# Streaming encoder layer: the 16 left-over tokens of each output half as one 128x128 block

## The chip, the cores and the metric

One core of a Trainium2 chip runs the whole layer. The metric is the device time of one execution in microseconds (us), lower is better; the kernel before takes 793.34 us (median of three runs).

## The reference

One layer over 16 meta and 1024 prompt tokens, and over 32 sample tokens, all of width 1024: RMSNorm, an input projection, an RG-LRU group and a Conformer group, and at the end, where the change lies, the output projection of the two branches with a norm and the residual:

```python
y = jnp.einsum('btm,md->btd', jnp.concatenate([y_r, y_c], axis=-1), w_out.astype(x.dtype))
return x + rms_norm(y, post_g), rg_buf_new, rg_h_new, cv_buf_new
```

Meta tokens are dropped from the output, so 1056 tokens of 1024 channels leave the layer, in two output tensors (1024 prompt tokens and 32 sample tokens).

## The kernel before

Everything up to the output projection works with channels on the partitions and tokens along the free axis. The output projection is a 2x2 block product done with seven half-size products in place of eight (PRODUCTS, L156). Its two column halves are the first and second 528 tokens (TH = 528). STEPS = 28 steps s of eight contraction tiles each; a step makes one 128-channel tile for 528 tokens. From step FINAL = 12 on, each step finishes one channel tile e of one half h: steps 12 to 19 the first half, 20 to 27 the second. The last two steps (26 and 27) are each cut in two chunks of tokens (CHUNK_A, 272 tokens, then CHUNK_B, 256).

Each engine has its own instruction stream, written out by hand, and they meet in semaphores.

TensorE runs the matmuls of the steps (L956 to L958, three products of high and low parts for full precision). In the step after a finished channel tile it transposes this tile to tokens on partitions (turn_half, L1234): four 128x128 transposes (L1245) and one of the last 16 columns (L1246), as 528 = 4 x 128 + 16. For the chunks, turn_tiles (L1248, rows of L1251) does the same, called from turn_6a, sums_turn_7a and turn_6b. sums (L1254, rows of L1256) adds the squares over the channels with a matmul against a constant column; its output has one column per token tile.

ScalarE casts each step's weight block (L1761), squares (L1834) and scales (L1836) the finished tile, and copies the transposed columns back from PSUM (place_half: L1792 for the 4 x 128 tokens, L1793 for the 16; place_a: L1796, L1797). roots (L1800) takes the square root of the mean squares: for whole tiles at L1803, for the 16 rows at L1805.

VectorE adds each product into c_out (L2188 to L2200, in the chunks L2260), makes the low part of the weights (L2165) and of the operands (L2169), adds up the squares (L2209, L2266), takes the reciprocals (rstd, L2214 and L2216), and makes the output (y_out, L2228): c_out times the reciprocal plus the residual, one token tile at a time, 1024 channels per row. At the end it also copies the last transposed channel tile from PSUM (L2287).

OUT_TILES (L213) lists the token tiles in three groups: five of the first half (the last has 16 tokens), then tiles 2 to 4 of the second half (the last has 16 tokens), then tiles 0 and 1 of the second half. VectorE makes the tiles of the first group between the steps, those of the second after the chunks A, those of the third at the very end, each in two halves of 512 channels.

SP (SyncE) issues all loads and stores of this stage in one order of program: weight blocks (load_out, L656), in front of one of them the residual rows of the first group (load_residual, L689), after step 23 those of the other groups, and then the stores in the order of OUT_TILES (L707; L713 for the last group, four stores of 128 rows x 512 channels). Each store first waits for y_ready of its tile. A tile that holds prompt and sample tokens takes two DMAs. The 16-token tiles take one load and one store each, 16 rows of 1024 channels. The program ends when all stores have landed.

Of the kernel before, what the change touches and what calls it, by code (L numbers as in the profile page):

```python
# [29 lines left out]
P = 128  # L30
# [169 lines left out]
def b_sums(p):  # L200
# [12 lines left out]
OUT_TILES = [[(0, P), (P, P), (2 * P, P), (3 * P, P), (4 * P, 16)],  # L213
             [(TH + 2 * P, P), (TH + 3 * P, P), (TH + 4 * P, 16)], [(TH, P), (TH + P, P)]]
# [3 lines left out]
def build(nc, x_prompt, x_sample, state_rg_h, state_rg_conv, state_cv_conv, meta_tokens, pre_norm_g,  # L218
# [158 lines left out]
    with ctx:  # L377
# [114 lines left out]
        ss_root = sem("ss_root")  # L492
        ss_rs = sem("ss_rs")
# [37 lines left out]
        def _(sp):  # L531
# [421 lines left out]
        def _(pe):  # L953
# [280 lines left out]
            def turn_half(s):  # L1234
# [13 lines left out]
            def turn_tiles(j, src, bank):  # L1248

                for i, (c0, rows) in enumerate(OUT_TILES[j]):  # L1250
                    mm = pe.transpose(ps[0:rows, bank, i * P:(i + 1) * P], src[:, i * P:i * P + rows], ident[:, :])  # L1251
                mm.then_inc(o_turned, 1)

            def sums(j, src, fst, last):  # L1254
                for i, (c0, rows) in enumerate(OUT_TILES[j]):
                    mm = pe.matmul(ps[0:rows, 7, i:i + 1], src[:, i * P:i * P + rows], mean_w[:, 0:1],  # L1256
# [4 lines left out]
            for s in range(PAIRED):  # L1261
# [3 lines left out]
                for k in range(KT):  # L1265
# [24 lines left out]
            def turn_6a():  # L1290
                pe.wait_ge(o_scaled, half + 1)
                pe.wait_ge(o_placed, half)
                turn_tiles(1, c_a[0], 4)

            def sums_6a():
                pe.wait_ge(o_ssq, half + 1)
                pe.wait_ge(ss_root, 5)
                sums(1, ssq[1][:, CHUNK_A[0]:TH], True, False)

            def sums_turn_7a():  # L1300
                pe.wait_ge(last_sqd, 1)
                sums(1, last_sq[1], False, True)
                pe.wait_ge(o_scaled, half + 2)
                turn_tiles(1, c_a[1], 6)

            def turn_6b():
                pe.wait_ge(o_scaled, half + 3)
                pe.wait_ge(o_placed, half + 1)
                turn_tiles(2, c_b, 4)

            def sums_6b():
                pe.wait_ge(o_ssq, half + 2)
                pe.wait_ge(ss_root, 5 + 3)
# [11 lines left out]
            turn_tiles(2, o_last, 5)  # L1325
# [5 lines left out]
        def _(act):  # L1331
# [455 lines left out]

            def place_half(f, e, h):
# [3 lines left out]
                A(c_half(e, h)[:, 0:4 * P], ps[:, 4, 0:4 * P], ACT.Copy)  # L1792
                A(o_small[h][:, e // 4, e % 4 * P:(e % 4 + 1) * P], ps[0:16, 5, 0:P], ACT.Copy).then_inc(o_placed, 1)  # L1793

            def place_a(e, bank):
                A(c_half(e, 1)[:, 2 * P:4 * P], ps[:, bank, 0:2 * P], ACT.Copy)  # L1796
                A(o_small[1][:, e // 4, e % 4 * P:(e % 4 + 1) * P], ps[0:16, bank, 2 * P:3 * P], ACT.Copy)\  # L1797
                    .then_inc(o_placed, 1)

            def roots(j):  # L1800
                act.wait_ge(ss_done, j + 1)
                n, whole = TILE_BASE[j], sum(rows == P for c0, rows in OUT_TILES[j])
                A(rs_o[:, 0, n:n + whole], ps[:, 7, 0:whole], ACT.Sqrt, bias=eps_col[:, :]).then_inc(ss_root, whole)  # L1803
                if j < 2:
# [515 lines left out]
```

## Time and profile before

| | us |
|---|---|
| median of three runs | 793.34 (792.53 to 793.53) |
| the profiled execution, its own time | 792.69 |
| its span in the profile | 790.9 |
| TensorE matmul busy | 778.8 (98% of the span) |
| VectorE busy | 643.0 (81%) |
| ScalarE busy | 421.9 (53%) |
| GpSimd busy | 360.2 (46%) |

The profile is one execution. Its span is the time between the first and the last recorded instruction or transfer, and the execution's own time is 1.8 us longer. Starts below are in us from the start of the span. TensorE's granted clock was full over nearly the whole span (mean 0.996).

### The profile page before, as it was taken

How to read it: one execution, taken by the hardware profiler on the slowest of the kernel's cores; microseconds unless marked ns; L12 is line 12 of the kernel's file. 1: busy time of each engine (PE TensorE's matmuls, PEld its weight loads, DVE VectorE, ACT ScalarE, POOL GpSimd, SP SyncE). 2: the span in 40 equal slices, each digit the busy share in tenths (PEclk: the TensorE clock that was granted, in tenths of full speed). 3: DMA queues.
4: the chain of work that ended last, by engine and by line, in shares of the span. 5: the costliest groups of instructions: out<-in, count | busy, mean ns of one | idle time of the engine just before them, and what ended most of it. 6: DMA issues, size and time to landing. Idle time of an engine off the chain costs nothing. (4 is left out here: it accounts for less than half of the span.)

```text
span 790.9 us, 12758 instructions
## 1 busy us (share of the span) xinstructions
PE 778.8 (98%) x5200; PEld 763.8 (97%) x5200; DVE 643.0 (81%) x562; ACT 421.9 (53%) x663; POOL 360.2 (46%) x220
## 2 busy tenths in 40 slices
PE   8999999999999999999999999999999999999996
PEld 6999999999999999999999999999999999999995
DVE  6789999999998976986995997984237986798674
ACT  6621366356347448348249369963505434576652
POOL 5423536538547557556556755000014982492000
PEclk9999999999999999999999999999999999999998
DMA  8411232272572661551521220325259232535363
GB/s 276 97 55 54 81 108 80 86 181 83 131 186 56 158 168 57 149 132 53 107 81 39 68 81 27 111 55 161 81 171 303 83 108 81 160 107 148 98 216 114
DMA packets 101164, 90.76 MB, mean 115 GB/s; under 512 B 3179, under 2 KB 85099, under 8 KB 101122
## 3 DMA queue, kind: packets, MB, share of 16 engines
q1 hardware_dynamic: 93792, 72.30, 29.4%
q0 software_dynamic: 7328, 17.90, 10.3%
q8 instruction: 26, 0.43, 0.2%
q14 instruction: 16, 0.13, 0.1%
q10 hardware_dynamic: 2, 0.00, 0.0%
HBM read 76.94 MB, written 30.03 MB: 135 GB/s over the span
## 5 line engine op out<-in xcount | busy, mean ns | idle before, releaser
L956 PE MATMUL ps<-act_hi,w_hi 128*128 128x352 f32 (+5 forms) x1392 | 445.5, 320 | 0.2
L958 PE MATMUL ps<-act_hi,w_lo 128*128 128x352 f32 (+5 forms) x1392 | 439.9, 316 | 0.0
L957 PE MATMUL ps<-act_lo,w_hi 128*128 128x352 f32 (+4 forms) x1328 | 422.0, 318 | 0.0
L1969 DVE SCALAR_TENSOR_TENSOR ps<-cv_in,par_cv,ps 128x1086 f32<-128x1086 f32 x232 | 313.8, 1353 | 7.8
L956 PEld LDWEIGHTS ps<-act_hi,w_hi 128*128 128x128 f32 x1392 | 261.8, 188 | 5.2 <-issue 4.3
L958 PEld LDWEIGHTS ps<-act_hi,w_lo 128*128 128x128 f32 x1392 | 262.2, 188 | 0.0
L957 PEld LDWEIGHTS ps<-act_lo,w_hi 128*128 128x128 f32 x1328 | 250.0, 188 | 0.2
L739 POOL TENSOR_TENSOR w_lo<-wstage,w_hi 128x1024 fp32r<-128x1024 f32 x40 | 97.3, 2441 | 69.6 <-ACT w_hi L1340 69.4
L957 PE MATMUL ps<-act_hi,w_hi 128*128 128x264 f32 (+2 forms) x256 | 73.1, 285 | 0.0
L1340 ACT ACTIVATE w_hi<-wstage 128x1024 fp32r<-128x1024 f32 x46 | 47.6, 1052 | 23.8 <-PE ps L958 16.9
L956 PE MATMUL ps<-act_lo,w_hi 128*128 128x264 f32 x192 | 55.5, 289 | 0.0
L958 PE MATMUL ps<-act_lo,w_lo 128*128 128x264 f32 x192 | 54.7, 285 | 0.0
L760 POOL TENSOR_TENSOR rg_xl<-rg_x,rg_xh 128x1080 fp32r<-128x1080 f32 x8 | 20.2, 2528 | 67.1 <-DVE rg_xh L2145 40.7
L957 PEld LDWEIGHTS ps<-act_hi,w_hi 128*128 128x128 f32 x256 | 48.2, 188 | 0.0
L783 POOL TENSOR_TENSOR y_rg<-rb,y_rg 128x1024 f32<-128x1024 f32 x7 | 16.8, 2401 | 60.8 <-DVE rb L2014 60.8
L1498 ACT ACTIVATE ra<-ps,par_rg 64x360 f32<-64x360 f32 x48 | 26.7, 557 | 32.8 <-PE ps L995 32.0
L2001 DVE SCALAR_TENSOR_TENSOR rg_x<-rg_in,par_rg,rg_x 128x1080 f32<-128x1080 f32 x21 | 38.6, 1837 | 0.9 <-ACT rg_x L1479 0.4
L745 POOL TENSOR_SCALAR tanh_g<-tanh_g 128x1072 f32<-128x1072 f32 x7 | 20.5, 2930 | 37.8 <-ACT tanh_g L1576 28.9
L1967 DVE TENSOR_SCALAR ps<-cv_in,par_cv 128x1086 f32<-128x1086 f32 x8 | 11.3, 1412 | 32.1 <-POOL cv_in L753 31.8
L956 PEld LDWEIGHTS ps<-act_lo,w_hi 128*128 128x128 f32 x192 | 36.2, 189 | 0.2
L958 PEld LDWEIGHTS ps<-act_lo,w_lo 128*128 128x128 f32 x192 | 36.3, 189 | 0.0
L753 POOL TENSOR_TENSOR cv_in<-tanh_g,cv_in 128x1040 f32<-128x1040 f32 (+1 forms) x14 | 15.7, 1144 | 40.8 <-ACT cv_in L1431 40.8
(246 smaller groups left out, 1000.1 us busy)
## 6 DMA issues: line engine op xcount, KB each, us to landing
wstage<-in_w_in SPq DMA_DIRECT2D x40, 512.0 KB, 3.9
w_sums<-in_w_out POOLq DMA_DIRECT2D x16, 1024.0 KB, 8.4
silu_spill<-silu_gc SPq DMA_DIRECT2D x8, 528.0 KB, 2.7
yr_spill<-y_rg SPq DMA_DIRECT2D x8, 528.0 KB, 4.8
silu_l<-silu_spill SPq DMA_DIRECT2D x8, 528.0 KB, 3.6
yr<-yr_spill SPq DMA_DIRECT2D x2, 2112.0 KB, 10.6
wstage<-in_cv_w_pw SPq DMA_DIRECT2D x8, 512.0 KB, 4.7
wstage<-w_sums SPq DMA_DIRECT2D x8, 512.0 KB, 5.6
```

Source lines behind the costliest of these rows:

```text
L739: TT(WLO[slot], wstage[:, stage], WHI[slot], ALU.subtract).then_inc(w_los, 1)
L745: pool.tensor_scalar(tanh_g[:, :], tanh_g[:, :], 1.0, None, ALU.add).then_inc(one_added, 1)
L753: TT(cv_in[:, b, lo:hi], src, cv_in[:, b, lo:hi], ALU.mult).then_inc(glu_done, 1)
L760: TT(rg_xl[:, :], rg_x[:, :], rg_xh[:, :], ALU.subtract).then_inc(rgxl, 1)
L783: TT(y_rg[:, 0:SEQ], rb[:, META:META + SEQ], y_rg[:, 0:SEQ], ALU.mult).then_inc(y_done, 1)
L956: pe.matmul(out, wh, xh, start=start, stop=False)
L957: pe.matmul(out, wh, xl, start=False, stop=False)
L958: return pe.matmul(out, wl, xh, start=False, stop=stop)
L1340: A(WHI[slot], wstage[:, stage], ACT.Copy).then_inc(w_his, 1)
L1498: A(ra[own, cols], ps[own, bank, 0:R_CH], ACT.Tanh, scale=0.5, bias=par_rg[own, b, Q_BA:Q_BA + 1])
L1969: STT(out=acc, in0=src, scalar=w, in1=acc, op0=ALU.mult, op1=ALU.add).then_inc(taps, 1)
L2001: STT(out=rg_x[:, :], in0=rg_in[:, k:k + R_LEN], scalar=par_rg[:, b, P_RW + k:P_RW + k + 1], in1=rg_x[:, :], op0=ALU.mult, op1=ALU.add).th ...
```

## The change

The 16 left-over tokens of a half are no longer transposed channel tile by channel tile. Once all eight channel tiles of the half are scaled, ScalarE gathers their 16 columns each into one 128x128 block (channels on partitions; column e x 16 + n is token n of channel tile e), and TensorE transposes the block once. Partition e x 16 + n then holds the 128 channels of tile e of token n. The squares of the 16 tokens are spread eight times, so that the sums come out on all 128 partitions; root, reciprocal and y_out then work on 128x128 elements instead of 16x1024. The residual of these tokens is loaded in the same form, eight DMAs of 16 rows x 128 channels, and they are stored by eight. Besides, the last copy of VectorE (L2287) moves to ScalarE, ahead of its last root.

```diff
+REST = TH - 4 * P
...
-    o_small = [yr[0:16, 2:4, 0:512], yr[0:16, 4:6, 0:512]]
-    X_HOME = [yr[:, 2 * i:2 * i + 2, TH:TH + 512] for i in range(4)] + [yr[0:16, 6:8, 0:512]]
+    o_rest = [yr[:, 2, 0:P], yr[:, 4, 0:P]]
+    c_rest = [yr[:, 2, P:2 * P], yr[:, 4, P:2 * P]]
+    sq_rest = [yr[:, 2, 2 * P:3 * P], yr[:, 4, 2 * P:3 * P]]
+    last_sq_rest = yr[:, 4, 3 * P:4 * P]
+    X_HOME = [yr[:, 2 * i:2 * i + 2, TH:TH + 512] for i in range(4)] + [yr[:, 6, 0:P]]
...
-    X_HOME[7] = act_x[0:16, 12, 0:D].rearrange("p (a n) -> p a n", a=2)
+    X_HOME[7] = act_x[:, 12, 0:P]
...
             def load_residual(j):
                 for i, (c0, rows) in enumerate(OUT_TILES[j]):
+                    if rows < P:
+                        [(r, src, r0, m)] = token_rows(xp_v, xs_v, c0, rows)
+                        for e in range(KT):
+                            sp.dma_start(X_HOME[TILE_BASE[j] + i][e * REST:(e + 1) * REST],
+                                         src[r0:r0 + m, e * P:(e + 1) * P]).then_inc(xr_loaded[j], 16)
+                        continue
...
                         sp.wait_ge(y_ready, n + 1)
+                        if rows < P:
+                            [(r, dst, r0, m)] = token_rows(y_prompt[0], y_sample[0], c0, rows)
+                            for e in range(KT):
+                                sp.dma_start(dst[r0:r0 + m, e * P:(e + 1) * P],
+                                             X_HOME[n][e * REST:(e + 1) * REST]).then_inc(y_stored, 16)
+                                stores += 1
+                            continue
...
                 row = c_half(e, h)
+                if f == KT - 1:
+                    turn_rest(0, ps[:, 5, 0:P])
                 for i in range(4):
-                    pe.transpose(ps[:, 4, i * P:(i + 1) * P], row[:, i * P:(i + 1) * P], ident[:, :])
-                pe.transpose(ps[0:16, 5, 0:P], row[:, 4 * P:TH], ident[:, :]).then_inc(o_turned, 1)
+                    mm = pe.transpose(ps[:, 4, i * P:(i + 1) * P], row[:, i * P:(i + 1) * P], ident[:, :])
+                mm.then_inc(o_turned, 1)
+
+            def turn_rest(h, out):
+
+                pe.wait_ge(rest_set, h + 1)
+                pe.transpose(out, c_rest[h], ident[:, :])
+
+            def turn_tiles(src, bank):
+
+                for i in range(2):
+                    mm = pe.transpose(ps[:, bank, i * P:(i + 1) * P], src[:, i * P:(i + 1) * P], ident[:, :])
+                mm.then_inc(o_turned, 1)
+
+            def sums(j, src, fst, last, rest=None):
                 for i, (c0, rows) in enumerate(OUT_TILES[j]):
-                    mm = pe.matmul(ps[0:rows, 7, i:i + 1], src[:, i * P:i * P + rows], mean_w[:, 0:1],
+                    col = src[:, i * P:(i + 1) * P] if rows == P else rest
+                    mm = pe.matmul(ps[:, 7, i:i + 1], col, mean_w[:, 0:1],
                                    start=fst and i == 0, stop=last, skip_group_check=True)
...
                         pe.wait_ge(o_ssq, KT)
-                        sums(0, ssq[0], True, True)
+                        pe.wait_ge(rest_sqd, 1)
+                        sums(0, ssq[0], True, True, sq_rest[0])
...
             def sums_turn_7a():
                 pe.wait_ge(last_sqd, 1)
-                sums(1, last_sq[1], False, True)
+                pe.wait_ge(last_rest_sqd, 1)
+                sums(1, last_sq[1], False, True, last_sq_rest)
                 pe.wait_ge(o_scaled, half + 2)
-                turn_tiles(1, c_a[1], 6)
+                turn_rest(1, ps[:, 6, 2 * P:3 * P])
+                turn_tiles(c_a[1], 6)
...
+            def gather_rest(h, scaled):
+
+                act.wait_ge(o_scaled, scaled)
+                if h == 0:
+                    act.wait_ge(b_low, 4 * KT)
+                A(c_rest[h].rearrange("p (e n) -> p e n", e=KT), c_out[:, 0:KT, h * TH + 4 * P:(h + 1) * TH], ACT.Copy)\
+                    .then_inc(rest_set, 1)
...
-                A(c_half(e, h)[:, 0:4 * P], ps[:, 4, 0:4 * P], ACT.Copy)
-                A(o_small[h][:, e // 4, e % 4 * P:(e % 4 + 1) * P], ps[0:16, 5, 0:P], ACT.Copy).then_inc(o_placed, 1)
+                if f == KT - 1:
+                    A(o_rest[0], ps[:, 5, 0:P], ACT.Copy)
+                A(c_half(e, h)[:, 0:4 * P], ps[:, 4, 0:4 * P], ACT.Copy).then_inc(o_placed, 1)
...
                     A(c_half(e, h), c_half(e, h), ACT.Copy, scale=par[:, e, P_PG:P_PG + 1]).then_inc(o_scaled, 1)
+                    if f == KT - 1:
+                        gather_rest(0, KT)
...
             square_scale(KT - 1, *CHUNK_A, last_sq[1], last_sqd, 2)
+            gather_rest(1, half + 2)
+            A(last_sq_rest.rearrange("p (e n) -> p e n", e=KT), per_tile(last_sq[1][:, 2 * P:2 * P + REST]), ACT.Copy)\
+                .then_inc(last_rest_sqd, 1)
...
             A(last_sq[2], c_half(KT - 1, 1)[:, 0:CHUNK_B[1]], ACT.Square).then_inc(last_sqd, 1)
+            act.wait_ge(o_turned, half + 4)
+            act.wait_ge(last_sqd, 2)
+            A(c_half(KT - 1, 1)[:, 0:2 * P], ps[:, 5, 0:2 * P], ACT.Copy).then_inc(o_placed, 1)
             roots(2)
...
+            def rest_squares(h):
+
+                dve.wait_ge(o_ssq, (KT, half + 1)[h])
...
+                dve.tensor_copy(sq_rest[h].rearrange("p (e n) -> p e n", e=KT),
+                                ssq[h][:, 4 * P:TH].unsqueeze(1).broadcast_to([P, KT, REST])).then_inc(rest_sqd, 1)
...
                 if rows < P:
-                    o = o_small[min(j, 1)]
+                    x, o = X_HOME[n], o_rest[j]
...
             y_out(1, 1)
             y_out(1, 2)
-            dve.wait_ge(o_turned, half + 4)
-            dve.wait_ge(last_sqd, 2)
-            dve.tensor_copy(c_half(KT - 1, 1)[:, 0:2 * P], ps[:, 5, 0:2 * P]).then_inc(o_placed, 1)
             rstd(2)
```

rest_squares(0) stands behind the squares of step 19, rest_squares(1) behind those of chunk A of step 26. place_a changes as place_half does, with the rest placed for the last channel tile alone. roots and rstd lose their separate 16-row instructions. The place in PSUM of a transposed rest and the semaphores rest_set, rest_sqd and last_rest_sqd are new.

## Rows read from the trace of the kernel before

**Rows 1.** Page, part 1: busy us, share of the span, instructions.

```profile
PE 778.8 (98%) x5200; PEld 763.8 (97%) x5200; DVE 643.0 (81%) x562; ACT 421.9 (53%) x663; POOL 360.2 (46%) x220
```

**Rows 2.** Timeline of ScalarE: start us, us, what, idle before and its releaser.

```profile
676.30 1.06 ACT L1761 ACTIVATE w_hi<-stage 128x1024 fp32r<-128x1024 f32 x1 [3.25 <-PE ps L958]
...
682.18 1.06 ACT L1761 ACTIVATE w_hi<-wstage 128x1024 fp32r<-128x1024 f32 x1 [3.26 <-PE ps L958]
...
720.69 1.06 ACT L1761 ACTIVATE w_hi<-stage 128x1024 fp32r<-128x1024 f32 x1 [0.79 <-PE ps L958]
...
727.10 1.06 ACT L1761 ACTIVATE w_hi<-wstage 128x1024 fp32r<-128x1024 f32 x1 [0.78 <-PE ps L958]
```

**Rows 3.** Timeline of TensorE's weight loads at one small transpose.

```profile
745.55 0.09 PEld L1246 LDWEIGHTS ps<-ident,c_out 128*16 128x16 f32 x1
745.66 0.19 PEld L956 LDWEIGHTS ps<-act_lo,w_hi 128*128 128x128 f32 x1
```

**Rows 4.** TensorE: the small transposes by shape, and the only stall at a transpose.

```profile
L1246 PE MATMUL ps<-ident,c_out 128*16 128x128 f32 x14 | 3.8, 273 | 0.0
...
769.16 0.66 PE L1245 MATMUL ps<-ident,c_out 128*128 128x128 f32 x4 [0.22 <-ACT c_out L1836]
```

**Rows 5.** Timeline of VectorE from TensorE's last product to the end.

```profile
781.99 0.48 DVE L2280 SCALAR_TENSOR_TENSOR act_x<-ps,par,act_x 128x256 f32<-128x256 f32 x1 [0.33 <-PE ps L958]
...
782.71 1.28 DVE L2228 SCALAR_TENSOR_TENSOR act_x<-c_out,rs_o,act_x 128x1024 f32<-128x1024 f32 x1
783.91 1.27 DVE L2228 SCALAR_TENSOR_TENSOR act_x<-yr,rs_o,act_x 16x1024 f32<-16x1024 f32 x1
785.11 0.41 DVE L2287 COPY c_out<-ps 128x256 f32<-128x256 f32 x1
785.44 0.14 DVE L2214 RECIPROCAL rs_o<-rs_o 128x2 f32<-128x2 f32 x1
785.62 2.74 DVE L2228 SCALAR_TENSOR_TENSOR act_x<-c_out,rs_o,act_x 128x512 f32<-128x512 f32 x4
```

**Rows 6.** Timelines of ScalarE and of TensorE in the same stretch.

```profile
784.01 0.26 ACT L1803 ACTIVATE rs_o<-ps,eps_col 128x2 f32<-128x2 f32 x1 [0.76 <-PE ps L1256]
...
783.30 0.60 PE L1256 MATMUL ps<-mean_w,act_x 128*128 128x1 f32 x4 [0.34 <-ACT act_x L1870]
```

**Rows 7.** Timeline of SP's queue: start of an issue, how long it took.

```profile
784.02 0.34 SPq L707 DMA_DIRECT2D out<-act_x  x1
784.41 0.43 SPq L707 DMA_DIRECT2D out<-act_x  x1
785.20 0.60 SPq L707 DMA_DIRECT2D out<-act_x  x1
...
786.40 2.32 SPq L713 DMA_DIRECT2D out<-act_x  x4
```

**Rows 8.** Windows of the end (DMA share and GB/s come last); issue to landing.

```profile
787.80:788.50 0.70, 0.00 (x0) 0.00 (x0) 0.56 (x1) 0.00 (x0) 0.00 (x0) 0.50 1.02 395
...
out<-act_x SPq DMA_DIRECT2D x4, 256.0 KB, 2.0
```

**Rows 9.** Timelines of ScalarE and of TensorE around the sums of the second group.

```profile
774.98 0.52 ACT L1856 ACTIVATE c_out<-c_out,par 128x272 f32<-128x272 f32 x1
...
776.63 0.63 PE L1256 MATMUL ps<-mean_w,act_x 128*128 128x1 f32 x6
```

**Rows 10.** Timeline of VectorE: its idle time behind step 19.

```profile
733.46 0.70 DVE L2196 TENSOR_TENSOR c_out<-c_out,ps 128x528 f32<-128x528 f32 x1 [1.73 <-PE ps L958]
```

**Rows 11.** SP's queue: first and last two of six loads in a row; a lone store.

```profile
753.86 0.82 SPq L689 DMA_DIRECT2D act_x<-in_x_prompt  x2
...
755.65 0.90 SPq L689 DMA_DIRECT2D act_x<-in_x_prompt  x2
...
770.92 0.64 SPq L707 DMA_DIRECT2D out<-yr  x1
```

**Rows 12.** SP's queue: the weight loads behind the first residual loads.

```profile
729.53 6.78 SPq L656 DMA_DIRECT2D wstage<-w_sums  x2
```

More of the change, by code:

```diff
@@ L492, in build @@
         ss_root = sem("ss_root")
+        rest_set = sem("rest_set")
+        rest_sqd = sem("rest_sqd")
+        last_rest_sqd = sem("last_rest_sqd")
         ss_rs = sem("ss_rs")
@@ L1791, in place_half @@
                     act.wait_ge(b_low, 4 * KT)
-                A(c_half(e, h)[:, 0:4 * P], ps[:, 4, 0:4 * P], ACT.Copy)
-                A(o_small[h][:, e // 4, e % 4 * P:(e % 4 + 1) * P], ps[0:16, 5, 0:P], ACT.Copy).then_inc(o_placed, 1)
+                if f == KT - 1:
+                    A(o_rest[0], ps[:, 5, 0:P], ACT.Copy)
+                A(c_half(e, h)[:, 0:4 * P], ps[:, 4, 0:4 * P], ACT.Copy).then_inc(o_placed, 1)
             def place_a(e, bank):
-                A(c_half(e, 1)[:, 2 * P:4 * P], ps[:, bank, 0:2 * P], ACT.Copy)
-                A(o_small[1][:, e // 4, e % 4 * P:(e % 4 + 1) * P], ps[0:16, bank, 2 * P:3 * P], ACT.Copy)\
-                    .then_inc(o_placed, 1)
+                if e == KT - 1:
+                    A(o_rest[1], ps[:, bank, 2 * P:3 * P], ACT.Copy)
+                A(c_half(e, 1)[:, 2 * P:4 * P], ps[:, bank, 0:2 * P], ACT.Copy).then_inc(o_placed, 1)
             def roots(j):
                 act.wait_ge(ss_done, j + 1)
-                n, whole = TILE_BASE[j], sum(rows == P for c0, rows in OUT_TILES[j])
-                A(rs_o[:, 0, n:n + whole], ps[:, 7, 0:whole], ACT.Sqrt, bias=eps_col[:, :]).then_inc(ss_root, whole)
-                if j < 2:
-                    A(rs_o[0:16, 0, n + whole:n + whole + 1], ps[0:16, 7, whole:whole + 1], ACT.Sqrt,
-                      bias=eps_col[0:16, :]).then_inc(ss_root, 1)
+                n, tiles = TILE_BASE[j], len(OUT_TILES[j])
+                A(rs_o[:, 0, n:n + tiles], ps[:, 7, 0:tiles], ACT.Sqrt, bias=eps_col[:, :]).then_inc(ss_root, 1)
             act.wait_ge(yr_in[1], 16)
@@ L2209, in add_squares @@
                     TT(two(ssq[h]), two(ssq[h]), got, ALU.add).then_inc(o_ssq, 1)
-            def rstd(j):
-                n, whole = TILE_BASE[j], sum(rows == P for c0, rows in OUT_TILES[j])
-                dve.wait_ge(ss_root, n + len(OUT_TILES[j]))
-                dve.reciprocal(rs_o[:, 1, n:n + whole], rs_o[:, 0, n:n + whole]).then_inc(ss_rs, 1)
-                if j < 2:
-                    dve.reciprocal(rs_o[0:16, 1, n + whole:n + whole + 1],
-                                   rs_o[0:16, 0, n + whole:n + whole + 1]).then_inc(ss_rs, 1)
+            def rest_squares(h):
+                dve.wait_ge(o_ssq, (KT, half + 1)[h])
+                if h == 0:
+                    dve.wait_ge(b_low, 4 * KT)
+                dve.tensor_copy(sq_rest[h].rearrange("p (e n) -> p e n", e=KT),
+                                ssq[h][:, 4 * P:TH].unsqueeze(1).broadcast_to([P, KT, REST])).then_inc(rest_sqd, 1)
+            def rstd(j):
+                n, tiles = TILE_BASE[j], len(OUT_TILES[j])
+                dve.wait_ge(ss_root, j + 1)
+                dve.reciprocal(rs_o[:, 1, n:n + tiles], rs_o[:, 0, n:n + tiles]).then_inc(ss_rs, 1)
             def y_out(j, i, a0=0, a1=2):
                 n, (c0, rows) = TILE_BASE[j] + i, OUT_TILES[j][i]
-                x = X_HOME[n][0:rows, a0:a1]
                 if rows < P:
-                    o = o_small[min(j, 1)]
+                    x, o = X_HOME[n], o_rest[j]
                 else:
-                    x = x.rearrange("p a (b n) -> p a b n", b=4)
+                    x = X_HOME[n][:, a0:a1].rearrange("p a (b n) -> p a b n", b=4)
                     o = c_out[:, 4 * a0:4 * a1, c0:c0 + P].rearrange("p (a b) n -> p a b n", b=4)
-                STT(out=x, in0=o, scalar=rs_o[0:rows, 1, n:n + 1], in1=x, op0=ALU.mult, op1=ALU.add).then_inc(y_ready, 1)
+                STT(out=x, in0=o, scalar=rs_o[:, 1, n:n + 1], in1=x, op0=ALU.mult, op1=ALU.add).then_inc(y_ready, 1)
+            half = PAIRED - FINAL
             out_low(0)
@@ L2243, in _ @@
                     add_squares(s, got)
+                    if s == FINAL + KT - 1:
+                        rest_squares(0)
                 next_operand_low(s)
@@ L2269, in _ @@
             add_chunk_squares(*CHUNK_A, 0, 1)
+            rest_squares(1)
             add_chunk(KT - 1, *CHUNK_A, 2, 2)
@@ L2273, in _ @@
             rstd(1)
-            dve.wait_ge(ss_rs, 4)
+            dve.wait_ge(ss_rs, 2)
             dve.wait_ge(o_placed, half + 2)
-            dve.wait_ge(xr_loaded[1], 16 * 4)
+            dve.wait_ge(xr_loaded[1], 16 * (3 + KT))
             y_out(1, 0)
```

31 lines of the change are left out of this document (14 added, 17 removed).

## The prediction

> **What bounds the kernel now.** I read the page's busy shares first: TensorE is busy for 98% of the span, VectorE for 81% [rows 1]. The reader is to see that until its last matmul TensorE sets the pace. That is confirmed in ScalarE's timeline [rows 2]: it casts a weight block (L1761) each time TensorE ends a step. Without transposes two steps start 5.88 us apart (676.30, 682.18); with the five transposes of a finished channel tile they start 6.42 us apart (720.69, 727.10). So five transposes cost 0.54 us of the bound engine. TensorE's weight loads [rows 3] show the share of the small one: L1246 starts at 745.55 and the next load at 745.66, so 0.11 us, though it has only 16 columns. It runs 14 times [rows 4].
>
> After the last matmul the bound moves. VectorE's timeline [rows 5]: last product at 781.99, an add, two token tiles of 1.2 us (782.71 and 783.91), a copy (785.11), a reciprocal (785.44), then the four half tiles from 785.62 to 788.36, 0.66 apart (the last lasts 0.75), with no idle time in between. The reader is to see that the 16-row tile takes as long as a 128-row tile, 1.27 us, since both have 1024 elements per partition. ScalarE's and TensorE's last rows [rows 6] end earlier: the sums at 783.90, the root at 784.27.
>
> Last, the queue of SP [rows 7]. The stores of tile (1, 1) are issued at 784.02 and 784.41, that of the 16 rows at 785.20, the four of the end from 786.40 on, each as soon as VectorE releases it. From 787.8 on the DMA engines are full at 395 GB/s [rows 8]; 262144 bytes at 395 GB/s are 0.66 us, just VectorE's pace. The span ends at 790.86, that is **4.46 us after the first of the last four stores is issued** (786.40). Since the DMA engines are full, I take these 4.46 us as a constant: 2.0 us to land [rows 8], three times 0.66, and 0.48 to the end. An earlier release of only the later three would gain nothing.
>
> **The change, part by part.**
>
> TensorE. Removed: 14 small transposes of turn_half, one each in turn_6a and turn_7a: 16. Added: two turn_rest. Net 14 x 0.11 = **-1.54 us**. Bounds: 0 (all of it hidden under waits) and 14 x 0.19 (the whole of a 128-column load, by [rows 3]). I take 0.11, as it is the start-to-start time. One stall exists, 0.22 us before the transposes at 769.16 [rows 4]; it waits for ScalarE's scaling, whose chain does not get longer, and the transpose behind it is still saved. The sums with 128 in place of 16 columns cost nothing: TensorE's six rows at 776.63 take 0.63 us together [rows 9], 0.11 each, with two narrow ones among them.
>
> ScalarE. Removed: 16 small copies; added: two gathers, two placements of the rest, one spread of squares, and the copy moved from VectorE, each an estimate of about 0.3 us and at most 0.41 (the copy of 128x256 [rows 5]) or 0.52 (an operation on 128x272 [rows 9]). Where does TensorE wait for one? last_rest_sqd, before sums_turn_7a: ScalarE ends its scaling at 775.50 and would be done with gather and spread two copies later, at 776.1 (at most 776.54), TensorE asks at 776.63 [rows 9]. Cost zero, with 0.1 to 0.5 us of cover. The gather of the first half stands in a step in which ScalarE idles 0.79 us before its cast [rows 2]: zero. The moved copy (0.41 at most) falls into the 0.76 us in which ScalarE waits for the sums until 784.01 [rows 6]: zero.
>
> VectorE. rest_squares twice: a copy of 128x128. The first stands in a step with 1.73 us idle [rows 10], the second is asked for by TensorE only with the sums of chunk A, a chunk of 24 matmuls later: zero. The 16-row tiles fall from 1.20 us start to start to about 0.25 (estimate: 128x512 takes 0.66 start to start and a copy of 128x256 0.33, both [rows 5]; a further half leaves 0.17 and a little for the start). The copy of 0.33 us is gone. The roots are ready at 784.27 [rows 6], the reciprocal needs another 0.2 [rows 5], so the four half tiles would start at 784.50 in place of 785.62: -1.12 us at VectorE.
>
> SP's queue, which decides. Each 16-row load and store becomes eight DMAs. What does one issue cost? Issued after a wait, 0.34 us [rows 7]; back to back, the six residual loads of 753.86 take until 756.55, the last two 0.90: 0.45 each and 0.01 to the next, so 0.46 start to start [rows 11]. The two stores at 784.02 and 784.41 are 0.39 apart. Lone 16-row stores took 0.60 and 0.64 us [rows 7, 11]. So the price of an issue in a row lies between 0.39 and 0.64; I take 0.46, the most frequent one in a row of plain patterns like these. In times of the trace of before (all of it comes 1.54 earlier once the small transposes are gone): tile (1, 1) is released at 784.02; its two stores take until 784.87; the rest is released at 784.2 and its eight stores take 8 x 0.46 = 3.68, until 788.55. The last four have been released from 785.25 on and wait in SP's queue. First of them 788.55 in place of 786.40: **+2.15 us**. The gain of VectorE is thus wholly hidden behind SP.
>
> The other places of the eightfold DMAs: load_residual(0) ends about 3.2 us later, so the weight load behind it moves from 729.53 to 732 [rows 12]; it is for step 26, and by the program's order its block is cast in step 24, five steps of 6.42 us after the cast of 727.10 [rows 2], near 759: zero. load_residual(1) and (2) end at 759.8 in place of 756.5; their data is used only behind the sums of 776.63 [rows 9], and the stores of the first tiles slip by 3.2 us with as much time ahead of them. The eight stores of the first half's rest start near 770.9 and end by 774.6, or 776.0 at 0.64; the next tile's sums begin at 776.63: zero.
>
> Sum: -1.54 + 2.15 = **+0.61 us**. The profiled execution took 792.69 us around its span of 790.9, 0.65 below the median of 793.34; its own time would be 793.3. Laid on the median: **793.95 us**, 0.08% more, no change that can be measured. (A difference of 0.2%, 1.59 us, is about what a measurement of this kernel can tell from none.)
>
> **The rivals.**
>
> *Issues are short.* If each costs 0.39 us, ten of them take 3.9 from 784.02: first last store 787.92, +1.52, sum -0.02: 793.3. For it: the pair at 784.02. Against: the loads in a row [rows 11]. Also no change.
>
> *Issues are no cost.* Then the end goes by VectorE: -1.54 - 1.12 = -2.66, 790.7, faster. For it speaks that no wait of SP for itself shows in the profile of before; against it the 0.46 us between loads that wait for nothing [rows 11]. This takes an issue below some 0.05 us, or one overlapped with others. The Trainium skill (DMA: Bandwidth & Descriptors, Issuing engines are not separate DMA queues) says that what a sequencer spends on starting a DMA is usually small beside the DMA itself. By that rule the sum would be -2.66; the trace disagrees for small transfers, 0.46 against 64 KB.
>
> *The small stores are dear: slower.* The place is SP between 784.87 and the first of the last four. At 0.64 each, the eight take 5.12: first last store 789.99, +3.59, sum +2.05: 795.4. For it: both lone 16-row stores took 0.60 and 0.64. Against: these have a two-part pattern, the new ones a plain one; and a third 16-row store, the one at 784.41, took 0.43. It decides from (1.59 - 0.61) / 8 = 0.12 more, 0.58 us each. The same sign would come from the DMA engines, if 16 short rows held them longer than an issue. The Trainium skill (DMA: Bandwidth & Descriptors, Bandwidth) says that transfers under 64 KB are dominated by descriptors, a rule against eight transfers of 8 KB; no row here prices one.
>
> *TensorE gives the gain back.* A new wait (rest_set, rest_sqd, last_rest_sqd) stalls it: up to 1.54 lost, sum up to +2.15, 795.5. The covers above speak against it.
>
> **How the numbers follow.** My forecast 0.50, short issues 0.13, no cost 0.13, dear small stores 0.18, the gain given back 0.06 (a third of it under the bound). Faster 0.13, same 0.50 + 0.13 + 0.02 = 0.65, slower 0.22. Range: from 792.0 (short issues, with a transpose worth 0.19 and a few tenths of spread) to 795.5 (dear stores); outside lie the case of no cost and a little of the slower ones. The likeliest case alone: 793.2 to 794.7.
>
> **What would show it.** Right: the steps from the first finished tile on start 6.31 us apart; TensorE's last matmul comes about 1.5 us earlier; SP's queue shows ten stores without a gap after tile (1, 1), then four more, the first of these more than 1.5 us after VectorE released it; VectorE's last work ends near 785.7 and the span some 5 to 6 us later. Wrong: the last four stores issued right after their tiles; a step of 6.42; a new wait of TensorE for ScalarE or VectorE; a last store that lands over 5 us after the first of the four.

## The result, and the profile after

The changed kernel takes **795.00 us** (median of 20 runs, 793.74 to 796.57), the kernel before 793.34: a ratio of 1.0020, interval 1.0014 to 1.0027. Run once more beside the kernel before on another occasion it took 795.00 against 792.79, ratio 1.0024 (1.0014 to 1.0035). So it is slower, as both intervals lie above 1. The prediction drew its line between no measurable change (chance 0.65) and slower (0.22) at 0.2%, 1.59 us. The measured 1.66 us lies on that line and the second measurement, 2.21 us, past it, but both intervals begin at 0.14%: which of the two cases came cannot be told. The forecast of 793.95 was 1.05 us too low, with the right sign and inside its range (792.0 to 795.5).

The forecast was a sum of two large terms, -1.54 us on TensorE and +2.15 on SP. Both can be read in the profile after. "The last product" is the operation with which VectorE takes up TensorE's last product of the projection. Line numbers there: L1793 is the cast of L1761 before, L2218 the low part of an operand (L2169), L2336 the last product (L2280), L2281 the output (L2228), L727 and L733 the stores L707 and L713, L722 the eight new ones.

The timeline of VectorE in the changed kernel, from TensorE's last product on:

```profile
781.59 0.48 DVE L2336 SCALAR_TENSOR_TENSOR act_x<-ps,par,act_x 128x256 f32<-128x256 f32 x1 [0.30 <-PE ps L978]
...
782.32 1.28 DVE L2281 SCALAR_TENSOR_TENSOR act_x<-c_out,rs_o,act_x 128x1024 f32<-128x1024 f32 x1
783.52 0.35 DVE L2281 SCALAR_TENSOR_TENSOR act_x<-yr,rs_o,act_x 128x128 f32<-128x128 f32 x1
783.85 0.17 DVE L2271 RECIPROCAL rs_o<-rs_o 128x2 f32<-128x2 f32 x1
784.05 2.74 DVE L2281 SCALAR_TENSOR_TENSOR act_x<-c_out,rs_o,act_x 128x512 f32<-128x512 f32 x4
```

Against [rows 5] the tile of 16 tokens falls from 1.20 us start to start to 0.33, the copy is gone, and the four half tiles start 2.46 us behind the last product in place of 3.63: 1.17 us gained here, 1.12 forecast. But the last product itself comes only 0.40 us earlier (781.59 against 781.99), not 1.54.

The timeline of SP's queue in the changed kernel:

```profile
783.63 0.32 SPq L727 DMA_DIRECT2D out<-act_x  x1
783.99 0.43 SPq L727 DMA_DIRECT2D out<-act_x  x1
784.46 0.91 SPq L722 DMA_DIRECT2D out<-act_x  x1
785.41 0.42 SPq L722 DMA_DIRECT2D out<-act_x  x1
...
788.18 0.42 SPq L722 DMA_DIRECT2D out<-act_x  x1
788.65 0.42 SPq L733 DMA_DIRECT2D out<-act_x  x1
```

Thirteen stores without a gap from 783.99 on. VectorE has the first half tile ready at 784.80 (784.05 plus 0.75), and SP issues it at 788.65: 3.85 us late, as no tile of [rows 7] was. The first of the last four stands 7.06 us behind the last product in place of 4.41, +2.65. With -0.40 that is +2.25, and the spans say the same: 793.1 against 790.9.

While SP issues the small stores, the DMA engines have next to nothing to do. Windows of the changed kernel (DMA share and GB/s come last):

```profile
787.00:788.00 1.00, 0.00 (x0) 0.00 (x0) 0.00 (x0) 0.00 (x0) 0.00 (x0) 0.50 0.08 17
788.00:789.00 1.00, 0.00 (x0) 0.00 (x0) 0.00 (x0) 0.00 (x0) 0.00 (x0) 0.50 0.08 17
790.00:791.00 1.00, 0.00 (x0) 0.00 (x0) 0.00 (x0) 0.00 (x0) 0.00 (x0) 0.50 1.05 402
```

At a share of 0.08 the eight transfers do not hold the engines; the wait is for SP's issues.

The medians differ by 1.66 and the two profiled executions by 2.33 (795.02 against 792.69). The profile of before is of an execution 0.65 below its median, the profile of after of one at its median; why this matters is shown below.

### The profile page after: what moved, and what is told of

The parts are those of the page before. It is cut to its first block, busy times and chain, and to the rows that moved or that the text cites. A ratio compares the mean times of both kernels' runs of the same rounds, so it can differ in the third digit from the quotient of the medians.

```text
span 793.1 us, 12748 instructions
## 1 busy us (share of the span) xinstructions
PE 777.9 (98%) x5186; PEld 762.8 (96%) x5186; DVE 641.0 (81%) x561; ACT 420.6 (53%) x651; POOL 360.4 (45%) x220
## 4 chain that ended last, share of the span: by engine, by line
PE 90%; ACT 3%; DVE 3%; issue 2%; DMA 0%; DVEq 0%; SPq 0%; ACTq 0%
PE ps L976 29%; PE ps L977 28%; PE ps L978 28%; PE ps L1015 2%; ACT conv_out L1736 1%; PE ps L1006 1%; DVE act_hi L2218 1%; PE ps L1267 1%; DMA x_in<-in_x_prompt 0%; DVE x_norm L1947 0%; DVE act_x L2281 0%; ACT ps L1875 0%; ACT c_out L1877 0%; DVE rg_x L2050 0%; PE ps L1284 0%
```

## The experiments

Two theories stood at the start, and a rival to each. **S**: SP's queue of issues is what delays the end (rival: the DMA engines, or the new form of the block). **P**: TensorE's gain is not seen because VectorE, slowed beside GpSimd, paces three steps (rival: the change's own new waits).

**The rest's stores on ScalarE's queue**, changed kernel; the first part stands in SP's queue of stores, the second behind ScalarE's last work:

```diff
+                        if rows < P and j == 1:
+                            stores += KT
+                            continue
...
             roots(2)
+            act.wait_ge(y_ready, 8)
+            for e in range(KT):
+                act.dma_start(y_sample[0][DEC - REST:DEC, e * P:(e + 1) * P],
+                              X_HOME[7][e * REST:(e + 1) * REST]).then_inc(y_stored, 16)
```

> The changed kernel, but the eight stores of the second half's rest are issued by ScalarE, behind its last root, in place of SP. Theory S (SP's issues are the queue that delayed the last four stores): the first of the last four is issued right after VectorE's first half tile, near 784.8 in place of 788.65, and the 4.45 us behind it stay, so 3.8 us less than the changed kernel: 791.2 us, 2.1 below the kernel before. Rival D (eight short transfers hold the DMA engines, whoever issues them): the last four are issued early but land late, and the time stays within 1 us of the changed kernel, 794 to 795.

Measured: 792.58 us beside 792.93 of the kernel before (ratio 0.9993, 0.9984 to 1.0002), so 0.35 below it. The changed kernel stands 1.66 above it: moving the stores is worth 2.0 us, and not 3.8. SP's and ScalarE's queues in its timeline:

```profile
783.89 4.83 ACTq L1926 DMA_DIRECT2D out<-act_x  x8
784.88 2.29 SPq L736 DMA_DIRECT2D out<-act_x  x4
```

The first of the last four is issued at 784.88, where S had it. But the span ends 5.9 us later, not 4.45: the four take 2.5 to 2.9 us to land in place of 2.0, and ScalarE's last small store is issued only at 787.9. The time, 792.58, lies between S (791.2) and its rival (794 to 795). S holds for the issue; the rest of the gain is lost behind it, on the way out.

**The block as one contiguous piece**, changed kernel, token n of channel tile e on partition 8n + e:

```diff
-                        for e in range(KT):
-                            sp.dma_start(X_HOME[TILE_BASE[j] + i][e * REST:(e + 1) * REST],
-                                         src[r0:r0 + m, e * P:(e + 1) * P]).then_inc(xr_loaded[j], 16)
+                        sp.dma_start(X_HOME[TILE_BASE[j] + i],
+                                     src[r0:r0 + m, :].rearrange("t (e c) -> (t e) c", e=KT)).then_inc(xr_loaded[j], 16)
...
-                A(c_rest[h].rearrange("p (e n) -> p e n", e=KT), c_out[:, 0:KT, h * TH + 4 * P:(h + 1) * TH], ACT.Copy)\
+                A(c_rest[h].rearrange("p (n e) -> p e n", e=KT), c_out[:, 0:KT, h * TH + 4 * P:(h + 1) * TH], ACT.Copy)\
```

(the store and the spread of the squares likewise).

> The changed kernel with the rest block's order turned around: token n of channel tile e lies on partition 8n+e in place of 16e+n, so the block is one contiguous piece of the output, and one load and one store take the place of eight and eight. All else as in the changed kernel. Theory S: no queue on SP, the end goes by VectorE, 3.8 us below the changed kernel: 791.2 us. Rival D: the same gain, so this run doesn't tell S from D, but it tells both from a third theory, V, by which the loss lies in the 128-partition form of the block itself (root, sums, residual): then it stays at 794 to 795.

Measured: 791.92 us beside 792.93 (ratio 0.9988, 0.9979 to 0.9997), 0.7 above the 791.2 of S. The 128-partition form is not what costs, as theory V had it. The first of the last four is issued at 785.14, 3.84 us behind the last product (781.30); the span ends at 789.9.

**One store made eight, nothing else**, kernel before:

```diff
                         sp.wait_ge(y_ready, n + 1)
+                        if j == 1 and rows < P:
+                            [(r, dst, r0, m)] = token_rows(y_prompt[0], y_sample[0], c0, rows)
+                            for e in range(KT):
+                                sp.dma_start(dst[r0:r0 + m, e * P:(e + 1) * P],
+                                             X_HOME[n][0:m, e // 4, e % 4 * P:(e % 4 + 1) * P]).then_inc(y_stored, 16)
+                                stores += 1
+                            continue
```

> The kernel before with one edit: the one store of the second half's 16 rows becomes eight, of 16 rows by 128 channels. Theory S: released at 785.2, eight issues of 0.46 to 0.52 us end at 788.9 to 789.3 in place of 785.8, the first of the last four moves from 786.40 to there: 2.5 to 2.9 us more, 795.8 to 796.2 us. If the loss of the changed kernel came from elsewhere (VectorE, GpSimd): no more than 0.5 us.

Measured: **796.41 us** beside 792.93 (ratio 1.0041, 1.0028 to 1.0055), 3.48 more. Its SP queue:

```profile
786.29 3.82 SPq L709 DMA_DIRECT2D out<-act_x  x8
790.15 1.89 SPq L720 DMA_DIRECT2D out<-act_x  x4
```

The last product was at 783.07, so the first of the last four stands 7.08 us behind it, +2.67 against 4.41, and the span ends 4.45 us later (794.6). That is the whole tail term of the changed kernel (+2.65) with none of the rest of the change. S is shown, by this run and by the windows above. The 0.8 us over it fit the long steps of theory P, which the profiled execution has too (casts at 688.69 and 695.61, 6.92 us apart): against the second profile of the kernel before, further down, which also has them and a span of 792.1, it is 2.5 us longer, about the tail term alone.

**The last copy alone moved to ScalarE**, kernel before:

```diff
             A(last_sq[2], c_half(KT - 1, 1)[:, 0:CHUNK_B[1]], ACT.Square).then_inc(last_sqd, 1)
+            act.wait_ge(o_turned, half + 4)
+            act.wait_ge(last_sqd, 2)
+            A(c_half(KT - 1, 1)[:, 0:2 * P], ps[:, 5, 0:2 * P], ACT.Copy).then_inc(o_placed, 1)
             roots(2)
...
-            dve.tensor_copy(c_half(KT - 1, 1)[:, 0:2 * P], ps[:, 5, 0:2 * P]).then_inc(o_placed, 1)
```

> The kernel before with only the last copy (L2287) moved from VectorE to ScalarE, ahead of its last root. If the end goes by VectorE's order of work: 0.33 us less, the last four stores 0.33 earlier, 793.0 us. Rival (the DMA engines are full at the end and set it): no change in time, though the stores are issued earlier.

Measured: 793.80 us beside 792.93 (ratio 1.0009, 1.0000 to 1.0018), 0.87 more. The first of the last four does come 0.33 us sooner behind the last product (4.08 in place of 4.41), yet it takes 5.16 us from there to the end in place of 4.46, as the four land in 2.5 to 2.8 us. From the last product to the end that is 9.24 us in place of 8.87: both expectations, 0.33 less and no change, were missed. And this kernel, equal to the one before up to the last 10 us, had three steps of 6.83, 6.65 and 6.66 us. That led to theory P in its final form.

**TensorE's term alone**, kernel before:

```diff
-                pe.transpose(ps[0:16, 5, 0:P], row[:, 4 * P:TH], ident[:, :]).then_inc(o_turned, 1)
+                mm.then_inc(o_turned, 1)
...
-                A(o_small[h][:, e // 4, e % 4 * P:(e % 4 + 1) * P], ps[0:16, 5, 0:P], ACT.Copy).then_inc(o_placed, 1)
```

> The kernel before without the 14 small transposes of turn_half (L1246) and their 14 placements by ScalarE (L1793); the channels of the 16 left-over tokens are thus mostly not in the output. Theory P (TensorE's gain is given back in the three steps in which VectorE is slow beside GpSimd, 6.65 us a step whatever TensorE saves): steps of 6.31 us outside these three, 6.65 inside, so about 0.3 us less in all: 792.6 us. Rival T (TensorE is the bound in every step, and what the changed kernel lost came from its new work): 14 x 0.11 = 1.54 less, 791.4 us.

Measured: 792.19 us beside 793.13 (ratio 0.9983, 0.9974 to 0.9992), 0.94 less, between the two. Its steps were 6.31 us, but 6.53, 6.65 and 6.67 in the stretch in question, and once 6.49 later. This kernel leaves most channels of the left-over tokens out of its output. By itself this run settles nothing: it shows that about a third of the 1.54 is not seen.

**GpSimd's operand sums moved** away from that stretch, in the changed kernel and in the one before:

```diff
-SUMS_FROM = {1: -1, 2: 1, 3: 6, 5: 14, 6: 18}
+SUMS_FROM = {1: -1, 2: 1, 3: 6, 5: 10, 6: 14}
...
                 elif p == 6:
+                    if k == 0:
+                        pool.wait_ge(oproj, 16)
                     pool.wait_ge(b_sum, b_sums(5) + k + 1)
...
-                    n, k = (4 if p == 1 else 2), s - SUMS_FROM[p]
+                    n, k = (4 if p in (1, 5) else 2), s - SUMS_FROM[p]
```

> The changed kernel with GpSimd's operand sums moved: the eight of product 5 run from step 10 on, four at a time, in place of step 14 on, and the eight of product 6 wait until step 15 is done. GpSimd then rests from about 688 to 708. Theory P: VectorE's operations there take their usual 0.7 us, the three steps of 6.65 us take 6.31, 1.0 us less than the changed kernel: 793.7 us (on a chip where the kernel before takes 792.9). Rival (the long steps come from new waits of the change, not from GpSimd): no change, 794.6 or more; also if the sums do the same harm in steps 10 and 11.

> The kernel before with the same move of GpSimd's sums. Theory P as read from the profile of before (steps of 6.42, VectorE up to 1.0 us behind but TensorE never waiting): no gain, within 0.3 us of the kernel before, 792.6 to 793.1. If the kernel before too has executions with the long steps, as those variants had that are the same up to there: up to 0.9 us less, 792.0.

Measured, both beside 793.13: the changed kernel 793.89 (ratio 1.0008, 0.9999 to 1.0017), the kernel before 792.61 (0.9994, 0.9985 to 1.0003), which is between its two expectations and, by its interval, not clear of zero. Against its own surplus of 1.66 and 2.21 the changed kernel is 0.9 to 1.45 better, the kernel before by 0.5; the first of these compares different occasions. ScalarE's casts, first in the changed kernel, then in the same with the sums moved (L1795):

```profile
688.58 1.06 ACT L1793 ACTIVATE w_hi<-w_stage 128x1024 fp32r<-128x1024 f32 x1 [0.93 <-PE ps L978]
695.24 1.06 ACT L1793 ACTIVATE w_hi<-wstage 128x1024 fp32r<-128x1024 f32 x1 [0.73 <-PE ps L978]
701.89 1.06 ACT L1793 ACTIVATE w_hi<-wstage 128x1024 fp32r<-128x1024 f32 x1 [0.73 <-PE ps L978]
708.54 1.06 ACT L1793 ACTIVATE w_hi<-w_stage 128x1024 fp32r<-128x1024 f32 x1 [0.73 <-PE ps L978]
714.85 1.06 ACT L1793 ACTIVATE w_hi<-w_stage 128x1024 fp32r<-128x1024 f32 x1 [0.93 <-PE ps L978]
```

```profile
694.50 1.06 ACT L1795 ACTIVATE w_hi<-wstage 128x1024 fp32r<-128x1024 f32 x1 [0.93 <-PE ps L980]
700.81 1.06 ACT L1795 ACTIVATE w_hi<-wstage 128x1024 fp32r<-128x1024 f32 x1 [0.93 <-PE ps L980]
707.12 1.06 ACT L1795 ACTIVATE w_hi<-w_stage 128x1024 fp32r<-128x1024 f32 x1 [0.92 <-PE ps L980]
```

6.66, 6.65, 6.65 and then 6.31; with the sums moved 6.31 in the same stretch. The changed kernel's timeline of TensorE's weight loads has the stall that goes with it, at the transposes of the finished tile, which wait for ScalarE's scaling and that for VectorE's addition:

```profile
693.01 0.42 PEld L1267 LDWEIGHTS ps<-ident,c_out 128*128 128x128 f32 x4 [0.34 <-ACT c_out L1877]
```

From the cast near 682 to the last product at VectorE the pair with moved sums takes 99.81 us (before, 681.97 to 781.78) and 98.29 (changed, 681.88 to 780.17): **-1.52**, where 1.54 was forecast. The 0.11 us of a transpose were right; what failed is that in the changed kernel as it stands all of them reach the end.

The same stretch is 99.81 us in both variants of the kernel before with moved sums and 98.29 in all three of the changed kernel. In two of these five GpSimd's weight sum (L908 before) comes ahead of a VectorE instruction and stretches it, yet it costs nothing. So with the operand sums out of the way VectorE makes up for such an overlap before TensorE has to wait; the long steps need the operand sums. VectorE and GpSimd in the last version below:

```profile
683.37 2.84 DVE L2220 TENSOR_TENSOR w_lo<-wstage,w_hi 128x1024 fp32r<-128x1024 f32 x1 [0.45 <-ACT w_hi L1796]
```

```profile
682.72 2.41 POOL L929 TENSOR_TENSOR w_stage<-w_stage,stage 128x1024 f32<-128x1024 f32 x1 [1.76 <-DMA stage<-in_w_out]
```

**Both kernels once more.**

> The kernel before itself once more, beside its own runs: a difference of 0, and a second profile. Theory Q (the long steps behind step 12 depend on which of GpSimd's weight sum and VectorE's operand subtraction starts first, near 685.6, and every kernel here can fall either way): either profile is possible; with GpSimd first (near 685.5) steps of 6.65 us, with VectorE first steps of 6.42. Its runs should then spread by more than 1 us, as they did before.

> The changed kernel itself once more, on the chip of its companions: 1.6 us above the kernel before, as in the first measurement. In its profile again, if GpSimd's weight sum starts first, three steps of 6.65 us; the first of the last four stores 7.0 us behind TensorE's last product and 4.45 us before the end of the span; the eight stores 0.91 and seven times 0.46 us apart.

Measured beside 792.79: the kernel before 792.84 (ratio 1.0000, 0.9991 to 1.0009), the changed one 795.00, 2.21 above where 1.6 was expected. The eleven runs of the kernel before lie six from 792.51 to 792.84 and five from 793.24 to 793.87; the profile is the highest. Two separate groups are not shown by this: of the 103 other runs of this kernel 23 lie in the gap. But the two profiles differ, and the rows show how (theory Q): the order in which VectorE and GpSimd start differs from execution to execution. VectorE and GpSimd in the first profile of before, GpSimd second:

```profile
685.71 0.71 DVE L2169 TENSOR_TENSOR act_hi<-conv_out,act_hi 128x528 fp32r<-128x528 f32 x1 [0.59 <-ACT act_hi L1777]
685.95 2.72 POOL L908 TENSOR_TENSOR w_stage<-w_stage,stage 128x1024 f32<-128x1024 f32 x1 [6.82 <-DMA stage<-in_w_out]
...
686.34 2.90 DVE L2169 TENSOR_TENSOR act_hi<-conv_out,act_hi 128x528 fp32r<-128x528 f32 x1
```

and in the second profile of the same kernel, GpSimd first:

```profile
685.93 2.41 POOL L908 TENSOR_TENSOR w_stage<-w_stage,stage 128x1024 f32<-128x1024 f32 x1 [6.43 <-DMA stage<-in_w_out]
686.10 2.81 DVE L2169 TENSOR_TENSOR act_hi<-conv_out,act_hi 128x528 fp32r<-128x528 f32 x1 [0.60 <-ACT act_hi L1777]
```

The same subtraction takes 0.71 us or 2.81. In the second case the two subtractions of this step take 4.56 us together in place of 3.53, VectorE starts 1 us more behind, and for three steps (6.80, 6.65 and 6.64 us, not 6.31, 6.42 and 6.42) it paces TensorE: 100.64 us from the cast near 682 to the last product, in place of 99.81. The order is decided by when a weight block lands relative to VectorE's work, within half a microsecond. The changed kernel's two profiles both have GpSimd first (685.49 against 685.81, 685.44 against 685.57), and so have the first two experiments on it.

So like can be set beside like. With GpSimd first, the stretch from the cast near 682 to the last product takes 100.64, 100.71 and 100.80 us in the kernel before and in the two variants of it that differ only in the last 10 us (the copy moved, the store made eight); in the changed kernel and its first two variants it takes 99.32 to 99.55. The means differ by **1.27 us**: that much of the 1.54 arrives. The -0.40 of the first two profiles compares an execution with VectorE first to one with GpSimd first.

The Trainium skill (SBUF — State Buffer, Who interferes with whom) states that a VectorE instruction with two SBUF inputs contends with a GpSimd instruction that reads SBUF, and that the order of issue decides which of two blocks the other. These rows agree: GpSimd's 2.41 us grow to 2.72 when it comes second, VectorE's 0.71 to 2.81, and additions with one input in PSUM keep their 0.69.

**The moved copy with the sums moved**, kernel before with the edit of the copy and that of GpSimd's sums, both as above:

> The kernel before with GpSimd's sums moved and the last copy moved to ScalarE: against the same without the moved copy (792.61 beside 793.13 of the kernel before, 0.52 below). If the moved copy is worth what VectorE saves: 0.33 us less, 0.85 below the kernel before. Rival (the last four stores land later when they follow the 16-row store more closely, as in the run of the copy alone, where they took 2.5 to 2.8 us to land in place of 2.0): 0.1 to 0.5 more than without the copy, 0 to 0.4 below the kernel before.

Measured: 792.93 us beside 792.79 (ratio 1.0002, 0.9993 to 1.0011). Without the moved copy it had been 0.52 below the kernel before, now 0.14 above: the rival holds in direction and overshoots its bound of 0.5 (0.66 between the two; 0.32 between the times themselves, 792.93 and 792.61). The steps are the same in both (99.81 us), so the difference is in the tail: the first of the last four is issued 4.07 us behind the last product and the span ends 5.13 us later, again with landings of 2.6 us; 9.2 us in all where 8.87 stood without the moved copy. Why the stores land later is not shown.

**Both mends together**: the changed kernel with the contiguous block and GpSimd's sums moved, and then the same with the one store of the block on ScalarE's queue, as in the first experiment.

> Both mends together: the changed kernel with the rest block in the order of one contiguous piece (one load, one store) and GpSimd's sums moved. Theories S and P together: 1.2 us below the run with the one piece alone (its three steps were 6.88, 6.63 and 6.66 us in place of 6.31), 790.7 us, 2.2 below the kernel before. Without P: 791.9.

> The version with the one piece and GpSimd's sums moved, in which the one store of the second half's rest is issued by ScalarE behind its last root. It took 0.92 us of SP, which issued the first of the last four 0.63 us after VectorE had it ready. If SP still sets the end: 0.6 us less, 790.2 us beside 793.1. If the DMA engines do (they are full from 785 on in that version): no more than 0.2 less, 790.6.

Measured: **790.83 us** beside 793.13, ratio 0.9971 (0.9959 to 0.9983), and 790.88 beside 792.79, ratio 0.9974 (0.9964 to 0.9984). This is the version that beats both kernels, by 2.3 us the one before and by some 4 the changed one. In the stretch in question its steps are 6.31 us. Whether it would gain by leaving the copy on VectorE was not run. The store on ScalarE brings nothing: the first of the last four then goes out 3.32 us behind the last product (783.88 and 780.56) in place of 3.85 (784.11 and 780.26), but the four land in 3.0 us in the median in place of 2.7, and from the first to the end it is 5.4 us in place of 4.8. Behind SP's queue stand the DMA engines, at 406 GB/s in the version without it:

```profile
786.00:787.00 1.00, 0.00 (x0) 0.00 (x0) 0.00 (x0) 0.00 (x0) 0.00 (x0) 0.50 1.05 406
```

(a window of 1 us of that version; DMA share and GB/s come last).

## Why the prediction was right, and where it was off

| step, as the prediction put it | forecast | measured |
|---|---|---|
| TensorE: 14 transposes net, 0.11 each | -1.54 | -1.52 with GpSimd's sums moved; -1.27 with GpSimd first in both; -0.40 between the two first profiles, of unlike executions |
| waits of TensorE for the new work of ScalarE and VectorE | 0 | 0, none is listed; asked for at 776.2, ready at 775.61 |
| VectorE's end | -1.12, hidden | -1.17, hidden behind SP |
| ten issues ahead of the last four stores | +2.15 | +2.65 |
| from the first of the last four to the end | 4.46, constant | 4.45 in the changed kernel and in the one with eight stores; 4.8 to 5.9 in the six that issue the four sooner |
| copies, gathers and the eight loads and stores elsewhere | 0 | 0, no new wait in the profile |

The prediction had the mechanism of the larger term, the sign and the range; two sizes were off, both to the same side: SP's term by 0.5 us, and TensorE's by 0.27 where like executions are compared. That the range held them is in part luck, as its upper end was laid out for other causes (dear stores, new waits).

*SP's queue decides* was right, and the run with the one store made eight shows it. The step's price, 0.46 us an issue, held for seven of the eight (0.46 us start to start), and for the eight stores of the first half (3.60 us together). The first of the eight took 0.91, which is the missing 0.5. I had put the long issues of [rows 7] and [rows 11] down to stores of 16 rows; that reading was wrong for [rows 7]. The 0.64 us of [rows 11] stand where the changed kernel's first small store takes 0.36, so there it may hold. The long one is the third DMA from the 448 KB store of tile (1, 1) on, in either form: its issue ends 1.78 us after that store's issue began in the kernel before (785.80 and 784.02), 1.74 in the changed one (785.37 and 783.63), 1.77 with a contiguous 128-partition store, and it lies between 1.74 and 1.78 in the eleven profiles read for it. That fits an issue that waits for something that the big store holds; what that is the rows do not say, and no run took the big store away.

*TensorE gives the gain back* was the rival that came true, but not by the mechanism that it named. None of the new waits stalls TensorE. The step that failed is the sentence that TensorE "sets the pace" in all steps, read from two pairs of casts. In 688 to 708 VectorE was already busy in the kernel before but for 0.42 us a step, and up to 1.01 us behind TensorE (its addition at 702.45, the cast at 701.44), and the profile that I had was of an execution in which this did not reach it. In the changed kernel's profile the long steps stand at a distance of 1.56 us (696.80 and 695.24):

```profile
702.45 0.69 DVE L2188 TENSOR_TENSOR c_out<-c_out,ps 128x528 f32<-128x528 f32 x1
```

```profile
696.80 0.69 DVE L2237 TENSOR_TENSOR c_out<-c_out,ps 128x528 f32<-128x528 f32 x1
```

Where GpSimd comes first, the distance is used up from the start, and a faster TensorE gains nothing: 6.65 us a step before, 6.65 after. Whether the saving alone would use it up where VectorE comes first was not seen. An estimate from these rows says no: three steps of 0.11 us on top of 1.01 are 1.3, short of 1.56.

What would have shown it beforehand is VectorE's busy share in that stretch: 18.73 of 20 us from 690 to 710 in the kernel before. It is 18.38 in the changed one, and 14.92 in that with the sums moved. The row of the kernel before:

```profile
690.00:710.00 20.00, 20.00 (x167) 19.94 (x167) 18.73 (x17) 14.86 (x25) 20.00 (x13) 1.00 0.37 106
```

and those of the other two:

```profile
690.00:710.00 20.00, 19.63 (x159) 19.00 (x158) 18.38 (x18) 13.73 (x21) 20.00 (x12) 1.00 0.37 106
```

```profile
690.00:710.00 20.00, 20.00 (x167) 20.00 (x166) 14.92 (x17) 14.16 (x23) 9.20 (x6) 1.00 0.37 106
```

(columns: length, then busy us of TensorE, its weight loads, VectorE, ScalarE and GpSimd). In the changed kernel TensorE misses 0.37 us, with the sums moved nothing.

Without the long steps the changed kernel should thus stand near +1.1 (-1.54 + 2.65) to the kernel before, and the pair with moved sums measures +1.28 (793.89 against 792.61); with GpSimd first in both it should be +1.4 (-1.27 + 2.65). The measured +1.66 and +2.21 have some 0.3 to 0.8 more than that. It would fit if the kernel before had VectorE first in a good part of its runs and the changed kernel hardly ever. The profiles cannot say: GpSimd is first in all four profiles of the changed kernel's form with the sums in place, and in four of the five of the other form. This rest stays open.

*The constant of 4.46* came out in the changed kernel (788.65 to 793.1) and is still no constant. Its parts did not hold there: the four issues take 1.89 us in place of 2.32 and land in 2.4 us in the median in place of 2.0, and the two cancel, which the prediction had not worked out. In the two variants of the kernel before with the copy moved, and in the four of the changed kernel that issue the last four sooner, the stores take 2.4 to 3.1 us to land and eat much of the gain, or more than all of it: with the copy moved the end comes 0.37 us later behind the last product (9.24 and 8.87). Full DMA engines would explain a gain that is lost, but not an end that comes later; this part has no shown cause.

## What to carry to other kernels

Cutting one 16-row transfer into eight costs SP 7 x 0.46 us in the place where it stands; ahead of the last stores of a kernel that is all on the path, and an order of the block that makes it one contiguous piece removes it at no cost. A saving on the busiest engine counts only in the steps that it paces in every execution: look for stretches in which the next engine is nearly always busy, as VectorE here (18.73 of 20 us), above all where VectorE and GpSimd both read SBUF, and take these apart first. One profile is one execution: before two are compared, see that they fell the same way. When stores are the end, a release that comes sooner need not be worth anything: the moved copy released them 0.33 us sooner and the end came 0.37 us later.

## What the runs showed of the hardware that was not expected

- Which of two overlapping instructions of VectorE and GpSimd starts first, here decided within half a microsecond by a landing, changed the stretch from the cast near 682 to the last product by 0.8 to 1.0 us (99.81 against 100.64 to 100.80). Moving GpSimd's sums narrowed the spread of the runs from 1.36 us to 0.85 in the kernel before and from 2.83 and 1.29 to 0.99 in the changed one.
- An issue of SP takes 0.34 us behind a wait, 0.42 back to back with 0.04 to the next, and up to 0.92 where a store of 448 KB was issued just before.
- While eight stores of 8 KB were issued in a row, the DMA engines moved 17 GB/s at a share of 0.08; with the four large ones 402.
- Eight stores of 16 rows took 0.60 us each on average on ScalarE's queue (4.83 us, single issues 0.39 to 0.84), beside four large ones on SP's, against 0.46 on SP's queue alone.
- A weight of 128 columns in place of 16 costs the sums nothing to speak of (six of them 0.6 us either way), and a transpose of 16 columns costs TensorE as much as one of 128: 0.11 us.
